# Pooling layers: squares summed on TensorE, and three banded products per tile instead of four

### Which function is being tuned?

```python
h = rms_norm(x, ln1_g)                              # x * rsqrt(mean(x*x) + 1e-6) * gain
xp = concat([hist, h], axis=1); csum = cumsum(xp)   # 15 rows of history (zeros for the prompt)
groups = []
for gi, win in enumerate((2, 4, 8, 16)):            # four groups of 256 channels
    cnt = minimum(t + 1 + n_hist, win)
    groups.append((csum_hi - csum_lo)[group gi] / cnt)
pooled = concat(groups) - h
mixed  = einsum('btgc,gcd->btgd', pooled, w)        # 256x256 per group
x = x + mixed * scale
...                                                 # then the MLP of the layer
```

### Which lines change?

The four adds of GpSimd per pooling are replaced by eight f32 products: tile g of a half is summed over the partitions by a 128x32 block of ones into partitions 32g to 32g+31 of one bank of PSUM, and the second half accumulates onto the first. The 128x288 result is copied into `squares[:, 0, :]` by VectorE; the one-column products that follow are unchanged, and their sum is 32 times the sum of the squares, hence 32 * D. The banded products of 128 columns and of 15 columns that had the same weights (`mixed[:, 0, f]`) become one of 143 columns, and within each half of four tiles the sample's products come first. In the hunk of `pool_head`'s VectorE part, the copy stands ahead of the two early `make_lo`. The diff, without the names and counts of semaphores:

```diff
@@ -516,9 +516,6 @@
                 if n == 2:
                     pool_own.step(pool, ins)
             ins.then_inc(S["added"].sem, 1)
-        if after[stage].startswith("pool"):
-            pool.wait_ge(S["pool_sq"].sem, S["pool_sq"].at(HALF))
-            pool_add_squares(pool, 0)
 
     def finish_pe(pe, stage):
         if after[stage].startswith("pool"):
@@ -528,6 +525,7 @@
             pe.wait_ge(S["pre_lo"].sem, S["pre_lo"].at(HALF))
             pool_project(pe, 0, 0)
             pool_project(pe, 0, 1)
+            pool_sum_squares(pe, 0)
 
     def finish_dve(dve, stage, end, half_used):
 
@@ -582,17 +580,16 @@
         nc.vector.tensor_tensor(pool_w_rest[:, :, :], pool_w[:, :, :], pool_w_r[:, :, :].bitcast(F32), ALU.subtract) \
             .then_inc(S["pool_w_lo"].sem, 1)
 
-    def pool_add_squares(pool, half):
-        def add(dst, src):
-            return nc.gpsimd.tensor_tensor(squares[:, dst, :], squares[:, dst, :], squares[:, src, :], ALU.add)
-
-        f = HALF * half
-        pool_own.step(pool, add(slice(f, f + 2), slice(f + 2, f + 4)))
-        ins = add(slice(f, f + 1), slice(f + 1, f + 2))
+    SUMS_AT = P
+
+    def pool_sum_squares(pe, half):
+
+        pe.wait_ge(S["pool_sq"].sem, S["pool_sq"].at(HALF * half + HALF))
+        for g in range(4):
+            mm = nc.tensor.matmul(PS[32 * g:32 * g + 32, 3, SUMS_AT:SUMS_AT + T], ones[:, 0:32],
+                                  squares[:, HALF * half + g, :], start=half == 0, stop=half == 1)
         if half:
-            pool_own.step(pool, ins)
-            ins = add(slice(0, 1), slice(f, f + 1))
-        ins.then_inc(S["pool_added"].sem, 1)
+            mm.then_inc(S["pool_grouped"].sem, 1)
 
     def pool_turn_history(pe):
         pe.wait_ge(S["pool_hist_in"].sem, S["pool_hist_in"].at(16))
@@ -729,11 +726,6 @@
             nc.gpsimd.tensor_tensor(diag[:, :, :], ident.unsqueeze(1).to_broadcast([P, C, P]),
                                     vecs[:, gains:gains + C].unsqueeze(2).to_broadcast([P, C, P]), ALU.mult) \
                 .then_inc(made.sem, 1)
-            if not halved:
-                pool.wait_ge(S["pool_sq"].sem, S["pool_sq"].at(HALF))
-                pool_add_squares(pool, 0)
-            pool.wait_ge(S["pool_sq"].sem, S["pool_sq"].at(C))
-            pool_add_squares(pool, 1)
 
         def history_hi(act):
             act.wait_ge(turned.sem, turned.at(1))
@@ -815,10 +807,12 @@
                     first_lo(dve, c)
             dve.wait_ge(pool_lo.sem, pool_lo.at(len(left)))
             pool_tail_lo(dve, 1)
+            dve.wait_ge(S["pool_grouped"].sem, S["pool_grouped"].at(1))
+            nc.vector.tensor_copy(squares[:, 0, :], PS[:, 3, SUMS_AT:SUMS_AT + T]).then_inc(S["pool_total"].sem, 1)
             make_lo(dve, a, early=True)
             make_lo(dve, a + 1, early=True)
             dve.wait_ge(sums.sem, sums.at(1))
-            dve_own.step(dve, nc.vector.tensor_scalar(var[:, 0:4], PS[:, 3, 0:4], 1.0 / D, EPS, ALU.mult, ALU.add))
+            dve_own.step(dve, nc.vector.tensor_scalar(var[:, 0:4], PS[:, 3, 0:4], 1.0 / (32 * D), EPS, ALU.mult, ALU.add))
             nc.vector.reciprocal(var[:, 0:4], var[:, 0:4]).then_inc(rms.sem, 1)
             dve.wait_ge(root.sem, root.at(2))
             dve.wait_ge(z.sem, z.at(2))
@@ -850,13 +844,15 @@
                 pe.wait_ge(pool_lo.sem, pool_lo.at(HALF))
                 pool_project(pe, 0, 0)
                 pool_project(pe, 0, 1)
+                pool_sum_squares(pe, 0)
             tail_product(pe, 0)
             pe.wait_ge(made.sem, made.at(1))
             state_rows_of(pe, 0)
+            pool_sum_squares(pe, 1)
             pe.wait_ge(pool_lo.sem, pool_lo.at(len(left)))
             pool_project(pe, 1, 0)
             pool_project(pe, 1, 1)
-            pe.wait_ge(S["pool_added"].sem, S["pool_added"].at(2))
+            pe.wait_ge(S["pool_total"].sem, S["pool_total"].at(1))
             flat = squares[:, :, :].rearrange("p c t -> p (c t)")
             one = ones[:, 0:1]
             for i in range(3):
@@ -868,25 +864,25 @@
             state_rows_of(pe, 1)
             pe.wait_ge(S["pool_band_in"].sem, S["pool_band_in"].at(16))
             pe.wait_ge(rms.sem, rms.at(1))
-            for c in range(C):
-                g, f = c // 2, slice(c * P, (c + 1) * P)
-                if c in (0, KT):
-                    pe.wait_ge(z_act.sem, z_act.at(2 if c == 0 else 3))
-                    pe.wait_ge(z_dve.sem, z_dve.at(1 if c == 0 else 3))
-                if c == C - 1:
+            for half in range(2):
+                pe.wait_ge(z_act.sem, z_act.at(2 + half))
+                pe.wait_ge(z_dve.sem, z_dve.at((1, 3)[half]))
+                if half:
                     pe.wait_ge(rows_out.sem, rows_out.at(1))
-                nc.tensor.matmul(PS[:, c, P:SEQ], mixed[:, 1, f], pool_band[:, g, P + HIST:2 * P + HIST],
-                                 start=True, stop=False)
-                nc.tensor.matmul(PS[:, c, 0:P], mixed[:, 0, f], pool_band[:, g, 0:P], start=False, stop=False)
-                nc.tensor.matmul(PS[:, c, P:P + HIST], mixed[:, 0, f], pool_band[:, g, P:P + HIST],
-                                 start=False, stop=False)
-                nc.tensor.matmul(PS[:, c, SEQ:T], mixed[0:LAST, 2, f], pool_band[0:LAST, g, 2 * P + HIST:BAND],
-                                 start=False, stop=True).then_inc(pooled.sem, 1)
+                tiles = [(c, c // 2, slice(c * P, (c + 1) * P)) for c in range(HALF * half, HALF * half + HALF)]
+                for c, g, f in tiles:
+                    nc.tensor.matmul(PS[:, c, SEQ:T], mixed[0:LAST, 2, f], pool_band[0:LAST, g, 2 * P + HIST:BAND],
+                                     start=True, stop=False, skip_group_check=True)
+                for c, g, f in tiles:
+                    nc.tensor.matmul(PS[:, c, P:SEQ], mixed[:, 1, f], pool_band[:, g, P + HIST:2 * P + HIST],
+                                     start=False, stop=False, skip_group_check=True)
+                    nc.tensor.matmul(PS[:, c, 0:P + HIST], mixed[:, 0, f], pool_band[:, g, 0:P + HIST],
+                                     start=False, stop=True, skip_group_check=True).then_inc(pooled.sem, 1)
 
...
```

More of the change, by code:

```diff
@@ L243, in build @@
         "pool_hist_in", "pool_w_in", "pool_band_in", "pool_w_hi", "pool_w_lo", "hist_turned", "hist_hi", "pool_hi",
-        "pool_lo", "gain_ready", "hist_lo", "vecs_in", "tail_hi", "tail_lo", "pool_sq", "pool_added", "pool_sums", "pool_rms", "pool_root", "gain_diag",
+        "pool_lo", "gain_ready", "hist_lo", "vecs_in", "tail_hi", "tail_lo", "pool_sq", "pool_grouped", "pool_total", "pool_sums", "pool_rms", "pool_root", "gain_diag",
         "pool_z", "z_out_act", "z_out_dve", "pooled_pe", "pooled_x", "state_rows_pe", "state_rows_out",
@@ L888, in close @@
                            (hist_hi, 1), (z, 6), (z_act, 3), (z_dve, 3), (pooled, C), (moved, C), (rows_pe, 2),
-                           (rows_out, 1), (made, 1), (S["pool_sq"], C), (S["pool_added"], 2), (S["tail_hi"], 2),
+                           (rows_out, 1), (made, 1), (S["pool_sq"], C), (S["pool_grouped"], 1), (S["pool_total"], 1), (S["tail_hi"], 2),
                            (S["tail_lo"], 2), (S["hist_lo"], 1), (S["pool_w_in"], 16), (S["pool_hist_in"], 16), (S["pool_band_in"], 16),
```

### What does the profiler show before the change?

One profiled execution on the slowest core, in us unless ns is written; L12 is line 12 of the kernel. 1 busy time (PEld: TensorE's weight loads), 2 busy tenths in 40 slices (PEclk: granted clock), 3 DMA queues, 4 the chain that ended last, 5 costly groups with the idle time before them and its releaser, 6 DMA issues. The chain is left out here.

```text
span 1381.2 us, 25166 instructions
## 1 busy us (share of the span) xinstructions
PE 1273.3 (92%) x11244; PEld 1220.4 (88%) x11244; DVE 814.7 (59%) x828; ACT 513.1 (37%) x566; POOL 70.7 (5%) x55
## 2 busy tenths in 40 slices
PE   5999999999799999986997687799999999999998
PEld 4999999876699999986886587699999998999997
DVE  5666633677646664348888763756663365666332
ACT  4434323532343433243671223243342344343332
POOL 2100000100000000000003200010000012000000
PEclk9999999997799999997998696799999999999998
DMA  6355445513025545444341000145454632454430
GB/s 215 109 170 169 166 157 168 188 63 103 31 92 156 179 152 173 163 147 122 122 138 33 12 1 4 47 142 164 154 180 153 203 122 96 154 180 153 166 109 35
DMA packets 99242, 175.83 MB, mean 127 GB/s; under 512 B 11616, under 2 KB 18808, under 8 KB 99150
## 3 DMA queue, kind: packets, MB, share of 16 engines
q1 hardware_dynamic: 98828, 174.35, 38.5%
q10 hardware_dynamic: 322, 0.10, 0.0%
HBM read 172.11 MB, written 2.33 MB: 126 GB/s over the span
## 5 line engine op out<-in xcount | busy, mean ns | idle before, releaser
L330 DVE TENSOR_TENSOR w_lo<-raw,w_hi 128x2048 fp32r<-128x2048 f32 (+1 forms) x104 | 237.7, 2286 | 284.7 <-ACT w_hi L316 284.5
L316 ACT ACTIVATE w_hi<-raw 128x2048 fp32r<-128x2048 f32 (+1 forms) x104 | 197.5, 1900 | 314.4 <-PE PS L347 313.3
L345 PE MATMUL PS<-mlp_x_hi,w_hi 128*128 128x288 f32 x1024 | 305.0, 298 | 5.1 <-PEq L1065 3.4
L345 PE MATMUL PS<-ff_hi,w_hi 128*128 128x288 f32 x1024 | 303.1, 296 | 0.0
L346 PE MATMUL PS<-ff_hi,w_lo 128*128 128x288 f32 x1024 | 302.1, 295 | 0.0
L346 PE MATMUL PS<-mlp_x_hi,w_lo 128*128 128x288 f32 x1024 | 302.1, 295 | 0.0
L347 PE MATMUL PS<-mlp_x_lo,w_hi 128*128 128x288 f32 x1024 | 301.1, 294 | 0.0
L347 PE MATMUL PS<-ff_lo,w_hi 128*128 128x288 f32 x1024 | 301.1, 294 | 0.0
L345 PEld LDWEIGHTS PS<-mlp_x_hi,w_hi 128*128 128x128 f32 x1024 | 191.9, 187 | 7.4 <-issue 3.8
L347 PEld LDWEIGHTS PS<-ff_lo,w_hi 128*128 128x128 f32 x1024 | 192.9, 188 | 0.0
L347 PEld LDWEIGHTS PS<-mlp_x_lo,w_hi 128*128 128x128 f32 x1024 | 192.8, 188 | 0.0
(11 more groups left out here) (457 smaller groups left out, 1485.6 us busy)
## 6 DMA issues: line engine op xcount, KB each, us to landing
raw<-in_w_up SPq DMA_DIRECT2D x64, 1024.0 KB, 5.3
raw<-in_w_down SPq DMA_DIRECT2D x64, 1024.0 KB, 5.0
raw<-in_attn_w_in SPq DMA_DIRECT2D x6, 1024.0 KB, 6.5
raw<-in_attn_w_out SPq DMA_DIRECT2D x4, 1024.0 KB, 5.2
raw<-in_rwkv_w_r SPq DMA_DIRECT2D x4, 1024.0 KB, 4.9
raw<-in_rwkv_w_k SPq DMA_DIRECT2D x4, 1024.0 KB, 5.1
raw<-in_rwkv_w_v SPq DMA_DIRECT2D x4, 1024.0 KB, 5.1
raw<-in_rwkv_w_o SPq DMA_DIRECT2D x4, 1024.0 KB, 5.1
```

The source lines that it names most:

```text
L316: nc.scalar.activation(w_hi[:, n % SPLITS, :, 0:width], raw[:, n % RAWS, :, 0:width], ACT.Copy) \
L330: nc.vector.tensor_tensor(w_lo[:, n % SPLITS, :, 0:width], raw[:, n % RAWS, :, 0:width], w_hi[:, n % SPLITS, :, 0:width].bitcast(F32), ALU ...
L345: nc.tensor.matmul(out, hi, rhs_hi(k), start=first and k == 0, stop=False)
```

### How fast was the old version?

| what | before |
|---|---|
| time, median of 3 runs | 1379.36 us (1375.3 to 1379.45) |
| the profiled execution: its time; span | 1383.01 us; 1381.2 us |
| TensorE products (PE), busy | 1273.3 us, 92% |
| VectorE (DVE), busy | 814.7 us, 59% |
| ScalarE (ACT), busy | 513.1 us, 37% |
| GpSimd (POOL), busy | 70.7 us, 5% |
| granted TensorE clock, mean share of full speed | 0.946 |

### Faster or slower?

Faster: a run takes 0.52% less time than it did.

| what | before | changed |
|---|---|---|
| time, median of 13 runs each | 1377.34 us (1374.48 to 1383.33) | 1370.77 us (1367.19 to 1375.23) |
| ratio, 95% interval | | 0.9948 [0.9931, 0.9965] |
| span of the profiled execution | 1381.2 us | 1369.0 us |

The change makes the kernel 0.52% faster, 6.6 us (the interval is 4.8 to 9.5 us). The direction is the predicted one and the time lies in the range, near its low end; the gain is half as large again as the 4.3 us that the prediction's terms came to. The predicted 1375.0 us was reckoned from 1379.4 us, the median of three runs, and over 13 runs the kernel before has 1377.34: of the 4.2 us by which the time came out lower than predicted, 2 are this and not the change.

A forecast was written before the change was run, and what follows sets the result against it. TensorE was taken to bound the kernel, so its waits and slow products in the two poolings count. 1379.4 - 3.7 (second pooling) - 0.6 (first) gave 1375.0 us, in 8 of 10 cases between 1370.5 and 1379.5.

The forecast's parts named there:

- the 4.3 us that the prediction's terms came to: Both poolings: gains of 3.7 us in the second and 0.6 us in the first, taken from 1379.4 us.
- TensorE's wait for GpSimd and the half clock behind it, 3.3 us: Second pooling: the 1.85 us stall and half-speed state rows (1.97 against 1.09 us) and projections go, about 3.3 us gained.
- 1.2 us per half for the products of squares, 1.8 us on the path: Second pooling: partly overlapping column groups cost 1.2 us per half; half the first four hides under the MLP-end wait, 1.8 us lost.
- the case that gives 1372 us: Products of squares on TensorE: the column groups overlap fully, and the kernel takes 1372 us.
- A banded product costs 0.28 us, so one fewer is worth 2.2 us per pooling: Banded products: a tile's four take 1.10 us, 0.28 us each; one fewer in eight tiles gains 2.2 us.
- The first pooling about even, its RMS 3 us late: First pooling: VectorE waits for column sums, then makes 4.49 us of weight halves; RMS near 37.5 instead of 34.30 us.
- 3 us late, 2.2 and 0.5 back: First pooling: RMS 3 us late; banded products return 2.2 us, VectorE freed of GpSimd's adds perhaps 0.5 us.
- its 33 us: First pooling: the column sums were to be ready at about 33 us, putting the RMS near 37.5 us.
- The way to a slower kernel: Column groups run serially, 2 us per half, and first pooling's banded products fall to half clock: 1384 us; chance of slower 0.07.
- 3.7 us for the second pooling and 0.6 for the first: Both poolings: second gains 3.7 us from stall, squares and banded terms; first, called about even, counted as 0.6 us.

### Why was the prediction right in direction and too small?

The kernel became 0.52% faster, 6.6 us by the medians. The main cause is the banded products: from the first of them to the MLP each pooling took 8.85 us and takes 5.9 to 6.0, 2.9 us less. Neither part of that edit gives it alone: merging two products of a tile gave 0.85 us, doing the sample's four products together ahead of the others 1.36. The second cause is the second pooling without the wait for GpSimd: 2.8 us with only the squares moved. The new products of squares cost 0.8 us there.

**TensorE's wait for GpSimd and the half clock behind it, 3.3 us: right.** Before, the second pooling's banded products started 13.75 us behind the issue of the load of the banded matrix, with which the pooling's own block starts (1147.31 - 1133.56), and now 10.39 us behind it (1138.14 - 1127.75). That is 3.4 us, with 0.3 us for the new products of squares taken off already; by itself the wait with its half clock was worth 3.6 to 3.7 us. With the banded part changed alone the wait stayed at 1.82 us, and the granted clock behind it was 0.51 (1.2 GHz) up to the MLP. With the squares moved alone there was neither. A kernel that only put VectorE's copy later made TensorE wait 0.96 us at the same place and had 1.97 us again, against 1.09, for the state rows (the products with `gain_diag`). In all three kernels with a wait there the half clock followed; in none of the five without did it.

**1.2 us per half for the products of squares, 1.8 us on the path: the first step that failed.** The 1.2 us was an estimate without a working. They take 0.69 us in four column groups and 2.1 to 2.2 us when all go to one group. So the groups overlap almost fully: the prediction named that as the case that gives 1372 us, and it was the true one; the 1.2 us for a partial overlap shows in no run. In the second pooling the first half's four products put the end of the MLP's block off by 0.5 us (its residual add ends at 1126.94 and the sums at 1127.47; before, the residual add was last), and the second half's delay the projections by 0.3 us (1131.77 - 1127.75 is 4.02 us from that load, where it was 1137.29 - 1133.56, 3.73). That is 0.8 us, not 1.8: 1.0 us of the missing gain. The Trainium skill says of this, in "TensorEngine Tiling (Array Packing)", Key Properties, that "Different tiles can execute LdWeights and Matmul in parallel". The trace agrees, with 0.69 us against 2.1 to 2.2.

**A banded product costs 0.28 us, so one fewer is worth 2.2 us per pooling: the second step that failed, in its size and more in its reason.** The banded products of each pooling gained 2.9 us, 1.4 us more than predicted in the two together. With the three products of a tile in the old order, the stretch from the first banded product to the MLP took 8.00 us, 0.85 less than before; with the new order but four products per tile, 7.49 us, 1.36 less; with both, 5.96. The prediction read only the total of a tile, 1.10 us, and shared it out evenly. In the new order three products of a tile with 128-row weights take 0.67 us together, and the sample's product among its like, with 47-row weights, takes 0.25 (1.00 us from the first of four at 1138.14 to the next product at 1139.14). That is 0.92 us for the same four products that took 1.10 when each tile went from 128-row to 47-row weights and back: the two changes cost 0.18 us per tile, and eight tiles of 0.92 us are 7.4, where 7.49 was measured. The merge then gives 1.53 us (7.49 - 5.96), but only 0.85 in the old order, where a change of weights follows each 143-column product: 0.45 us from that product's weight load to the next, against 0.24 in the new order (a pair takes 0.46 us, of which the first product takes 0.22). That the steps lengthen at this change is shown; that it is the height of the weights, and not something else in which the sample's products differ, is argued. The Trainium skill's "TensorEngine Tiling (Array Packing)", Key Properties, also says that a change of the tiling mode drains TensorE. The 0.18 us fits that; that 128-row and 47-row weights are two modes, and that it is a drain, no run here shows.

**The first pooling about even, its RMS 3 us late: the third step that failed.** The mechanism was right: VectorE waits for the column sums, copies them, and then makes 4.48 us of weight halves ahead of the RMS. With the copy behind the halves the RMS came at 34.20 us instead of 35.16. But the delay against the kernel before was 0.9 us and not 3, because the sums were ready at 30.3 us and not at 33: they are quick, the projections start 0.9 us earlier with VectorE free of GpSimd (its 128x2048 subtraction takes 2.29 us where it took 2.88), and the clock rose 2.2 us sooner, with 0.33 us weight loads up to 25.3 us and up to 27.4 before. The prediction gives no working for its 33 us; 1.2 us for each half, put behind the state rows of the kernel before, which end at 30.4 us (29.32 + 1.09), come to 32.8, so the same mis-sized products may be in it. The pooling gained 2.2 us. The prediction called it about even, its terms (3 us late, 2.2 and 0.5 back) come to a loss of 0.3, and its sum counts a gain of 0.6.

**The way to a slower kernel** would have been groups one after another together with half clock in the first pooling's banded products. With all squares summed in one group of columns both came true, 2.1 us per half and half clock there, and the kernel took 1376.3 us, not the 1384 that the prediction put on this case; its ratio to the kernel before is 0.9983 [0.9966, 1.0001], so the gain was lost, but no more.

Sum: the prediction had 3.7 us for the second pooling and 0.6 for the first; the traces show 5.7 and 2.2. They are of one execution each, and their 7.9 us stand against 6.6 us by the medians. In time alone the parts do not settle it: with the banded part changed alone the ratio to the kernel before is 0.9971 [0.9953, 0.9989], with the squares moved alone 1.0005 [0.9983, 1.0026], with both 0.9948. The gains of the two, 0.29% and none, come to less than the 0.52% of both; the intervals are too wide to say whether the rest is noise or the half clock that the wait for GpSimd leaves on the new banded products (11.07 us at half clock against 5.96).

### What carries over to other kernels?

Small f32 products on TensorE are priced by what they follow as well as by their count: read the steps between starts, one by one, and try grouping products whose weights have the same height together with merging, since here the two gave 2.9 us per pooling, and 1.36 and 0.85 alone. A sum over partitions that another engine does with adds can go to TensorE in four column groups almost for free, and the wait that it removes is worth more than its length if the clock falls behind it: 1.85 us of wait, 3.6 us with the half clock. Where two stages share code, the place of a small operation in an engine's queue has to be read in both: the copy that held up the RMS of one pooling by 0.9 us held up TensorE by 1 us in the other once it was moved.

### What was not expected of the hardware?

A wait of TensorE as short as 0.96 us, at the one-column products, was followed by half clock: 0.50 from the state rows on (1138.8 to 1145.0 us, in the kernel with the later copy). A wait of 0.8 us ahead of the first pooling's banded products was not followed by it in the changed kernel, nor with the squares alone or the merge in the old order (0.80 us both), but was in two others: with the order alone after 0.79 us (granted 0.60 over the banded products), and with one column group after 0.96 us (0.50 from 42.6 to 49.2 us). What decides between them stays open here. In the four stretches of banded products that met it, it added 2.2 to 5.1 us (8.14, 9.13 and 11.07 against 5.96, and 11.88 against 7.49), in a change that gains 6.6, and it makes one profile a poor witness for the total.

GpSimd's adds made VectorE's own work longer while both ran; in the two kernels with the adds these times are long, in the six without them short. Four 128x288 operations of the first pooling that took 4.07 us beside them take 1.80 us without, and a 128x128 copy in the second took 1.34 us and takes 0.23. The Trainium skill's "GPSIMD Engine Reference", Key points, names the sharing ("Shares its SBUF interfaces with VectorE"); these are its sizes here:

```profile
22.62 4.07 DVE L797 SCALAR_TENSOR_TENSOR x_lo<-X,vecs,x_hi 128x288 fp32r<-128x288 f32 x4
...
1137.27 1.34 DVE L610 CAST pool_tail_lo<-x_lo 128x128 fp32r<-128x128 f32 x1
```

```profile
21.74 1.80 DVE L789 SCALAR_TENSOR_TENSOR x_lo<-X,vecs,x_hi 128x288 fp32r<-128x288 f32 x4
...
1131.47 0.23 DVE L607 CAST pool_tail_lo<-x_lo 128x128 fp32r<-128x128 f32 x1
```

The first pair of rows is of the kernel before, the second of the changed one, both from timelines.
